# A decoder trunk on one core: which semaphore the high pass of the first down block waits for

## The diff under test

In the first down block of a slice, the high pass waits, quarter by quarter, for `act_split` instead of `up_done`; the waits of the low pass for `act_split` go away, as the high pass has had them. The products, their order and the other engines' programs stay as they are.

```diff
                         if o == 0:
                             pe.wait_ge(norm_hi, KC * (2 * layer + 1) + k + 1)
                         if o == 4:
-                            pe.wait_ge(up_done, i * 4 + (ups + k + 1))
+                            pe.wait_ge(act_split, i * 4 + (ups + k + 1))
                         pass_hi(slot, k, deep, slice(P * c, P * c + P), out_banks(n0 + o), hi, k == 0)
                     for k in range(deep):
                         if o == 0:
                             pe.wait_ge(norm_lo, KC * (2 * layer + 1) + k + 1)
-                        if o == 4:
-                            pe.wait_ge(act_split, i * 4 + (ups + k + 1))
                         last = pass_lo(slot, k, deep, slice(P * c, P * c + P), out_banks(n0 + o), lo, k == deep - 1)
                     last.then_inc(out_ready, 1)
```

## The computation

```python
def sqrelu_mlp(h, w_up, w_down):
    return jnp.square(jax.nn.relu(h @ w_up)) @ w_down

for i in range(DEPTH):
    ...
    xp = xp + sqrelu_mlp(rms_norm(xp, norm_mlp[i]), mlp_w_up[i], mlp_w_down[i])
    xs = xs + sqrelu_mlp(rms_norm(xs, norm_mlp[i]), mlp_w_up[i], mlp_w_down[i])
```

## Where the time went without the edit

| | |
|---|---|
| time, median of 3 runs | 2662.31 us (2662.26 to 2663.05) |
| profiled execution: time, span | 2662.31 us, 2660.3 us |
| mean granted clock of TensorE | 0.971 |
| busy: TensorE products | 2565.2 us (96%) |
| busy: TensorE weight loads | 2464.3 us (93%) |
| busy: VectorE | 1060.3 us (40%) |
| busy: ScalarE | 566.0 us (21%) |

### Profiler output for the unedited kernel

One profiled execution on the slowest core, in us unless ns is written; L12 is line 12 of the kernel. 1 busy time (PEld: TensorE's weight loads), 2 busy tenths in 40 slices (PEclk: granted clock), 3 DMA queues, 4 the chain that ended last, 5 costly groups with the idle time before them and its releaser, 6 DMA issues. The chain is left out here.

```text
span 2660.3 us, 35958 instructions
## 1 busy us (share of the span) xinstructions
PE 2565.2 (96%) x15690; PEld 2464.3 (93%) x15690; DVE 1060.3 (40%) x1234; ACT 566.0 (21%) x930; POOL 67.6 (3%) x56
## 2 busy tenths in 40 slices
PE   6899989999999999999999999899999999999998
PEld 6897769899999999999999987669899999999998
DVE  5234842433333333335523325643433333333433
ACT  5334842211011111103300112302211101101111
POOL 0001420000000000000000000000000000000000
PEclk8997989999999999999999989979999999999999
DMA  8412003111111111111311231131111111111101
GB/s 167 146 32 82 1 4 98 48 38 42 47 47 47 33 46 47 47 47 37 110 48 33 73 124 33 40 131 62 36 44 47 47 47 47 32 47 47 47 32 65
DMA packets 119524, 149.77 MB, mean 56 GB/s; under 512 B 23625, under 2 KB 94325, under 8 KB 119156
## 3 DMA queue, kind: packets, MB, share of 16 engines
q1 hardware_dynamic: 115112, 139.40, 17.2%
q0 software_dynamic: 1488, 8.87, 0.9%
q10 hardware_dynamic: 2844, 0.34, 0.1%
HBM read 122.87 MB, written 27.76 MB: 57 GB/s over the span
## 5 line engine op out<-in xcount | busy, mean ns | idle before, releaser
L1083 DVE TENSOR_TENSOR x<-x,ps 128x1074 f32<-128x1074 f32 x128 | 163.1, 1274 | 464.4 <-PE ps L296 464.2
L290 PE MATMUL ps<-h_hi,w_hi 128*128 128x358 f32 x1536 | 338.2, 329 | 0.0
L290 PE MATMUL ps<-h_hi,w_lo 128*128 128x358 f32 x1536 | 335.9, 327 | 0.0
L290 PE MATMUL ps<-act_hi,w_lo 128*128 128x358 f32 x1536 | 335.9, 327 | 0.0
L290 PE MATMUL ps<-act_hi,w_hi 128*128 128x358 f32 x1536 | 335.2, 326 | 0.0
L248 ACT ACTIVATE w_hi<-raw 128x1024 fp32r<-128x1024 f32 x180 | 187.5, 1050 | 664.1 <-PE ps L296 488.8
L276 PE MATMUL ps<-h_hi,w_hi 128*128 128x358 f32 x864 | 295.8, 343 | 12.7 <-DVE w_lo L253 11.1
L277 PE MATMUL ps<-h_lo,w_hi 128*128 128x358 f32 x864 | 283.7, 328 | 0.0
L296 PE MATMUL ps<-act_lo,w_hi 128*128 128x358 f32 x1536 | 271.6, 325 | 0.0
L290 PEld LDWEIGHTS ps<-h_hi,w_hi 128*128 128x128 f32 x1536 | 266.5, 190 | 1.0 <-issue 1.0
L1065 DVE SCALAR_TENSOR_TENSOR relu<-ps,rstd 128x1074 f32<-128x1074 f32 x64 | 81.7, 1277 | 465.9 <-PE ps L296 465.9
(11 more groups left out here) (298 smaller groups left out, 2624.5 us busy)
## 6 DMA issues: line engine op xcount, KB each, us to landing
raw<-in_mlp_w_up SPq DMA_DIRECT2D x32, 1024.0 KB, 5.6
raw<-in_mlp_w_down SPq DMA_DIRECT2D x32, 1024.0 KB, 4.9
raw<-in_mlstm_w_in SPq DMA_DIRECT2D x12, 1024.0 KB, 5.1
x<-scratch_x SPq DMA_DIRECT2D x16, 537.0 KB, 6.7
scratch_x<-x SPq DMA_DIRECT2D x1, 4296.0 KB, 45.5
scratch_x<-x POOLq DMA_DIRECT2D x1, 4296.0 KB, 13.8
scratch_og<-stage POOLq DMA_DIRECT2D x8, 537.0 KB, 3.0
x_tok<-in_x_prompt SPq DMA_DIRECT2D x8, 512.0 KB, 8.6
```

Source lines behind the costliest of these rows:

```text
L290: nc.tensor.matmul(ps[:, bank + g, 0:TG], w_block(w, slot, k, kc, cols), hi[:, k, g * TG:g * TG + TG], start=start and i == 0, stop=False)
L1083: nc.vector.tensor_tensor(grp(x[:, o, :]), grp(x[:, o, :]), ps[:, out_banks(n):out_banks(n) + 3, 0:TG], ALU.add).then_inc(out_free, 1)
```

## A guess before measuring

The prediction took TensorE to bound the kernel where the change acts: 16 slices x 1.34 us = 21.4 us, and 2662.3 + 21.4 = 2683.7 us. The range was 2679 to 2689 us, with slower by over 0.2% at 0.95.

## Timing with the edit

Slower: a run takes 0.8% more time than it did.

The changed kernel took 2683.87 us (median of 4 runs, 2683.04 to 2684.35), the kernel before 2662.47 us (4 runs beside it). The ratio is 1.008, with a 95% interval of 1.0065 to 1.0094: 21.4 us slower.

The account below looks back on a forecast made before the run.

Parts of the forecast that it names:

- TensorE bounds the slices, so a stop goes into the end one for one: In an MLP slice, down products idle 0.0 us at full clock, so any TensorE wait adds fully to the end.
- Only the fourth quarter is late: In a slice's first down block, the first three act_lo are made an up block or more earlier; only the fourth waits.
- The size: from the old place of the weight load to the end of act_lo, 1.34 us: Fourth quarter's high-pass weight load moves from 938.81 to about 940.15 us: 1.34 us lost in each of 16 slices.
- The 0.04 us that the prediction's sum had for the signal: Between act_lo's end and the fourth quarter's weight load: some 0.04 us, estimated from act_hi to act_lo gaps.
- The low pass gains nothing from losing its waits: In the first down block, the low pass loses its waits but waited for nothing before, so no time is won.
- The rival, that short rests lift the granted clock: Outside the second MLP, 1890 us run about 1.1% faster, ending at 2662 us; within 0.2%: 0.03, faster: 0.02.

## Looking back

### Why the prediction was right

The main cause: in each of the 16 MLP slices TensorE stands still for 1.33 us ahead of the fourth quarter of the first down block's high products, because they now wait until VectorE has finished act_lo of that quarter, which they don't use. The changed kernel's weight loads wait for act_lo 16 times, 21.3 us in all; the time rose from 2662.47 to 2683.87 us, by 21.4 us. With the old waits put back for the fourth quarter alone the kernel took 2662.16 us against 2663.08 us of the kernel before, no measurable difference.

- **TensorE bounds the slices, so a stop goes into the end one for one.** Right. 16 stops of 1.33 us are 21.3 us, and the span of the profiled execution grew from 2660.3 to 2681.8 us, by 21.5 us. Nothing was won back later in the slices, where TensorE had no idle time to give.
- **Only the fourth quarter is late.** Right. With only the first three of the four waits changed the kernel took the 2662.16 us just named. The first three act_lo are made while TensorE still works on up blocks: in the trace before, the third ends at 928.27 us, 9.55 us ahead of the weight load that needs it at 937.82 us.
- **The size: from the old place of the weight load to the end of act_lo, 1.34 us.** Right. act_lo takes 1.28 us and starts as the load would have started; with 0.05 us from its end to the load, the rows show 1.32 to 1.34 us. The 0.04 us that the prediction's sum had for the signal was close, but its ground was misread: the rows before have 0.20 us from the end of act_hi (937.52 + 1.11 = 938.63 us) to act_lo at 938.83 us; the small gap, 0.03 us, is the one from the end of relu_sq (937.52 + 1.28 = 938.80 us). The unit that counts is the weight load. In the unbroken stream it runs 0.16 us ahead of its product (944.04 us against 944.20 us in the changed kernel), so the wait holds up the load first: the idle time of the loads (21.3 us) matches the loss, and that of the products (16.5 us) does not. The Trainium skill says in "TensorE: Matmul & The Clock Gate", under "Architectural detail: the array is 16× 32×32, not 1× 128×128", that TensorE's queue can pull weight loads ahead of products in flight. The trace agrees, with these 0.16 us.
- **The low pass gains nothing from losing its waits.** Right. Its row shows 271.6 us and no idle time before and after. It had slack: when VectorE's chain was made 1.31 us longer under the old waits, TensorE stood still for only 0.19 us per slice, and the kernel took 2667.96 us against 2663.08 us.
- **The rival, that short rests lift the granted clock, did not happen.** The mean is 0.971 before and 0.970 after, and 1.00 in the second layer's MLP in both.

What would have hidden the wait is order, not speed: with every changed wait kept and the nine low products of the first three quarters put ahead of the fourth's high products, the kernel took 2662.32 us, as fast as before. That run also shows that waiting for this semaphore has no measurable cost in itself.

### What to carry to other kernels

Let each product wait for the operand that it reads, and not for one that is made later by another engine; where an engine runs without a break, one wait that is met 1.3 us late in each turn of a loop is the whole price (a rest of 2.64 us cost more than itself, as told below), and it can be read before the change as the producer's end less the consumer's start in the timeline. If a late operand can't be avoided, put work whose operands are ready in front of it; nine products were enough here. Count stops in the weight loads' rows, where the products' recorded ends cover a part of the rest.

### What the runs showed of the hardware that was not expected

The length of a rest matters beyond the rest itself. With stops of 1.33 us per slice TensorE's granted clock stayed at 1.00; with stops of 2.64 us (VectorE's chain made one 1.28 us operation longer) it fell to the lower of its two levels, 1.2 GHz, behind 13 of the 16 stops, to 0.52 over 3.48 us in one of them, and that cost some 20 us on top of the 42.3 us of waiting: 2724.31 us (one run) where 2704.9 us was expected from the waits alone. The added work on VectorE is not what lowers the clock: with the same work under the old waits, and stops of 0.19 us, the granted clock was 1.00 behind all 16. The Trainium skill tells in "TensorE: Matmul & The Clock Gate", under "HAM oscillation — how this bites in real kernels", of a kernel whose waits for a DMA, some 3 to 5 us in every turn of its loop, bring the clock down each time. The stops in these slices were shorter: those of 2.64 us brought it down in 13 of 16 slices, and those of 1.33 us in none.
